# Rebuilding the first mixer: interleaved preparation, corner-product inversions, interleaved output projection

## The diff under test

The projection's column tiles are reordered into thirteen pairs, each pair with its own splits of weights, evacuation and share of the preparation, written between the pairs for all engines. The barriers ahead of the projection, after it and after the preparation are gone. Square root and reciprocal of the head norms are replaced by two `pow` operations on GpSimd. The convolution's taps move from GpSimd to VectorE. The inversion keeps only the two 64 x 64 diagonal blocks of each matrix for five levels and adds the corner block at the end; masked products run as fillers between the levels. The output projection's weights are loaded and split during the inversion, and its rows are written between the steps of the solve. The diff, cut to its core:

```diff
+            pairs = [(24, 25), (16, 17), (18, 19), (12, 13), (14, 15), (20, 21), (22, 23),
+                     (4, 5), (8, 9), (6, 7), (10, 11), (0, 1), (2, 3)]
-            proj_T(lambda i, s, u: cols_dyn(w_in, i, s, u), 12, ...)
-            proj_T(..., 1, lambda i, s: pT[:, 24:26, 2:PITCH])
-            end_phase()
+            def pair_products(s):
+                @block.tensor
+                def _(pe):
+                    pe.wait_ge(pt_read, R0 + s + 1)
+                    for u in range(2):
+                        n = A0 + 2 * s + u
+                        pe.wait_ge(a_lo_done, n + 5)
+                        for kc in range(KC):
...
+                            for q, (wp, xp) in enumerate(PASSES):
+                                ins = pe.matmul(bank[4 + s % 2][:, u * T:u * T + T], (hi_a, lo_a)[wp][:, n % 4, w], ...)
+                        ins.then_inc(a_used, 1)
+            def split(*units):
+                @block.scalar
+                def _(act):
+                    for n in units:
+                        hi_unit(act, 0, n, AW, A0)
+                @block.vector
+                def _(dve):
+                    for n in units:
+                        lo_unit(dve, 0, n, A0)
...
+            @block.tensor
+            def _(pe):
+                pe.wait_ge(act_done, m["kk2"])
+                pe.wait_ge(act_done, m["gate"])
+                m["kksum"] = head_sums(pe, norm_buf, 6)
+            pair_products(7)
+            evacuate(6)
...
+            split(17, 18)
+            mix(6)
+            @block.vector
+            def _(dve):
...
+                dve.wait_ge(pe_done, m["kksum"])
+                for i in range(2):
+                    m["kkmax", i] = done("dve", dve.tensor_scalar(norm_buf[:, 2 * i:2 * i + 2, :], two(6 + i), 1e-24, None, ALU.max))
+            @block.gpsimd
+            def _(pool):
+                for i in range(2):
+                    pool.wait_ge(dve_done, m["kkmax", i])
+                    part = norm_buf[:, 2 * i:2 * i + 2, :]
+                    m["kknorm", i] = done("pool", pool.tensor_tensor(
+                        out=part, in0=part, in1=neg_half[:, :].unsqueeze(1).to_broadcast((P, 2, T)), op=ALU.pow))
-                m["kknorm"] = done("act", act.activation(norm_buf, norm_buf, ACT.Sqrt))
-                V(dve, dve.reciprocal(norm_buf, norm_buf))
-                V(dve, dve.tensor_tensor(kk[:, :, :], kk[:, :, :], norm_buf, ALU.mult))
...
+            pair_products(9)
+            evacuate(8)
+            split(21, 22)
+            @block.vector
+            def _(dve):
+                dve.wait_ge(act_done, m["aq"])
+                V(dve, dve.tensor_tensor(bt[:, :, :], bt[:, :, :], aa[:, :, :], ALU.mult))
+                for i in range(2):
+                    part = slice(2 * i, 2 * i + 2)
+                    dve.wait_ge(pool_done, m["kknorm", i])
+                    V(dve, dve.tensor_tensor(kk[:, part, :], kk[:, part, :], norm_buf[:, part, :], ALU.mult))
...
+            pair_products(10)
+            evacuate(9)
+            split(23, 24)
...
+            def level_products(l, filler=None):
+                # GpSimd: ct = abT * near[l]; TensorE, per group g and head h, both 64-row halves q:
+                                ins = pe.matmul(bank[g % 2][q, h * 64:h * 64 + 64], ct[l % 2][q, g, h, :], XP[q, g, 0, h, :], ...)
+                # ScalarE copies the result to ysb; then
+                                pe.matmul(bank[2 + g][q, h * 64:h * 64 + 64], XP[q, g, 1, h, :], ysb[q, g, h, :], ...)
+                                ins = pe.matmul(bank[2 + g][q, 256 + h * 64:256 + h * 64 + 64], ysb[q, g, h, :], XP[q, g, 1, h, :], ...)
+                # VectorE adds both to XP in one operation
...
+            level_products(1, lambda: products(0, 0))
+            keep_products(0, 0)
...
+            last_level(lambda: products(1, 2))
+            keep_products(1, 2)
...
+            solve(0, (0, 0))
+            token_rows()
+            correct(0, 1)
+            state(2)
+            outputs(0, (4, 4))
+            solve(1, (5, 7))
+            group_norm(0, (4, 4))
+            out_rows(0, range(NT))
+            correct(1, 6)
+            out_rows(1, range(NT))
+            outputs(1, (7, 5))
+            group_norm(1, (7, 5))
...
+            update_x(a_used, O0 + KC + 4, 1.0)
-            end_phase()
-            out_proj(a["even_w_out"][0], 1.0)
...
-        rms_norm_to_act(0, 1, barrier=True)
+        rms_norm_to_act(0, 1)
```

More of the change, by code:

```diff
@@ new lines, in conv_rwkv @@
+            abT, a21T = (raw_b[:, n, :].rearrange("p (g h c) -> p g h c", g=4, h=4) for n in range(2))
+            ct = [z[:, :].rearrange("p (g h c) -> p g h c", g=4, h=4) for z in (ln_g, ln_b)]
+            ysb = xn[:, 0, :].rearrange("p (g h c) -> p g h c", g=4, h=4)
+            near = prow[:, :, :].rearrange("p a b -> p (a b)").rearrange("p (l c) -> p l c", l=6)
+            upper3 = hf[:, :, :].rearrange("p a b -> p (a b)")[:, 0:3 * P].rearrange("p (a c) -> p a c", a=3)
+            sgf = sg[:, :, :].rearrange("p a b -> p (a b)")
@@ new lines, in conv_rwkv @@
+            s0 = sgf[:, 0:256].rearrange("p (i d) -> p i d", i=4)
+            near0, eye, near_up = sgf[:, 256:320], sgf[:, 320:384], sgf[:, 384:448]
+            zs = xn[:, 0, 0:HALF]
+            us = xn[:, 0, HALF:D]
+            yT = norm_buf
+            heads = [(slice(64 * e, 64 * e + 64), i, slice((2 * i + e) * 64, (2 * i + e) * 64 + 64))
+                     for e in range(2) for i in range(4)]
+            tiles = [slice(c * P, c * P + P) for c in range(2)]
+            parts = [slice(0, 64), slice(64, P)]
@@ L889, in _, with weight_columns @@
+            NPAIR = len(pairs)
+            A0, AW = open_units(2 * NPAIR)
+            O0, OW = open_units(KC)
+            R0 = npt[0]
+            npt[0] += NPAIR
+            split0 = counts["xp"] - KC
+            def weight_columns(tile):
+                lo, hi = (tile * P, tile * P + P) if tile < 24 else ((3072, 3136), (3136, 3232))[tile - 24]
+                return w_in[:, lo:hi].rearrange("(k p) n -> p k n", p=P)
             @block.gpsimd
             def _(pool):
+                pool.wait_ge(xpose_done, counts["xp"])
@@ L893, in _ @@
                 pool.dma_start(w_small[0:96, 512:1024], a["rwkv_g_up"][0]).then_inc(small_loaded, 16)
[L894 to L898, removed]
-            end_phase()
[L902 to L908, removed]
+                pool.memset(pT[:, :, 0:1], 0.0)
@@ new lines, in _ @@
+                m["pads"] = done("pool", pool.memset(pT[:, :, 1:2], 0.0))
+                G(pool, pool.memset(keep, 1.0))
+                m["keep"] = done("pool", pool.memset(keep.rearrange("p (c t) -> p c t", t=P)[:, :, 0:1], 0.0))
+                pool.wait_ge(pool_done, m["keep"])
+                pool.wait_ge(consts_loaded, 16 * len(consts))
+                for z in range(2):
+                    G(pool, pool.tensor_copy(near[parts[z], :, :], level[parts[z], 0:6, parts[z]]))
+                    G(pool, pool.tensor_copy(near0[parts[z], :], level0_t[parts[z], parts[z]]))
+                    G(pool, pool.tensor_copy(eye[parts[z], :], ident[parts[z], parts[z]]))
+                    G(pool, pool.tensor_copy(near_up[parts[z], :], upper[parts[z], 0, parts[z]]))
@@ new lines, in _ @@
+                G(pool, pool.tensor_copy(upper3[:, 0:2, :], upper[:, :, :]))
+                G(pool, pool.tensor_copy(upper3[:, 2, :], upper[:, 1, :]))
+                m["masks"] = done("pool", pool.memset(abT[:, :, :, :], 0.0))
+            @block.sync
+            def _(sp):
+                for s in range(2 * NPAIR):
+                    slot = (A0 + s) % 4
+                    sp.wait_ge(a_lo_done, A0 + s + 1)
+                    src = weight_columns(pairs[s // 2][s % 2])
+                    sp.dma_start(raw_a[:, slot, :].rearrange("p (k n) -> p k n", k=KC)[:, :, 0:src.shape[2]],
+                                 src).then_inc(a_loaded[slot], 16)
+                for n in range(KC):
+                    slot = (O0 + n) % 4
+                    sp.wait_ge(a_lo_done, O0 + n + 1)
+                    sp.dma_start(raw_a[:, slot, :], w_out[n * P:n * P + P, :]).then_inc(a_loaded[slot], 16)
@@ new lines, in split, with evacuate, _ @@
+            def split(*units):
[7 more added lines that the diff above has]
+                        lo_unit(dve, 0, n, A0)
+            def evacuate(s):
+                tile = pairs[s][0]
+                @block.scalar
+                def _(act):
+                    src = two(4 + s % 2)
+                    act.wait_ge(a_used, A0 + 2 * s + 6)
+                    if tile == 4:
+                        act.wait_ge(act_done, m["exps"])
+                    ins = act.activation(pT[:, tile:tile + 2, 2:PITCH], src, ACT.Copy)
+                    if tile >= 12:
+                        for u in range(2):
+                            j = tile - 12 + u
```

(285 more changed lines are left out.)

420 lines of the change are left out of this document (207 added, 213 removed).

## What the kernel has to compute

```python
def _conv_rwkv_mixer(h, ...):
    p = h @ w_in                                   # 256 x 1024 @ 1024 x 3232
    gate_b, gate_c, h_in = split(p_conv)
    y_conv = gate_b * _short_conv(gate_c * h_in, conv_w)
    p_rwkv = p_rwkv + (_shift(p_rwkv) - p_rwkv) * mu_shift
    r, k, v, dw, da, dg = split(p_rwkv)
    decay = exp(-exp(-softplus(-(w0 + tanh(dw) @ w_up)) - 0.5))
    a = sigmoid(a0 + da @ a_up);  g = sigmoid(dg) @ g_up
    kk = heads(k * k_k)
    kk = kk * rsqrt(maximum(sum(kk * kk, -1), 1e-24))      # per head of 64
    k_h = heads(k) * (1 + (a - 1) * k_a)
    y = _rwkv7_scan(r, decay, k_h, v, -kk, kk * a)         # 8 heads of 64, 256 steps
    y = group_norm(y) + sum(r * k_h * r_k, -1) * v
    return concat([y_conv, y * g]) @ w_out
```

## The kernel as it stood

| what | value |
|---|---|
| measured, median of 3 | 2520.48 us |
| profiled execution | 2520.36 us, span 2518.5 us |
| TensorE busy | 2251.1 us (89%) |
| VectorE busy | 1622.7 us (64%) |
| ScalarE busy | 1087.7 us (43%) |
| GpSimd busy | 219.3 us (9%) |
| mean granted TensorE clock | 0.918 |
| chain that ended last | TensorE 81%, VectorE 9%, ScalarE 3%, issue 3%, GpSimd 2% |

### Its profile

How to read it: one execution, slowest core, us unless ns; L and a number is a source line. 1 busy time by engine, 2 the same in 40 slices (tenths; PEclk the granted TensorE clock), 3 DMA queues, 4 the chain that set the end, 5 groups by cost and what they waited for, 6 DMA issues and landing times.

```text
span 2518.5 us, 35424 instructions
## 1 busy us (share of the span) xinstructions
PE 2251.1 (89%) x12277; PEld 1930.4 (77%) x12277; DVE 1622.7 (64%) x2581; ACT 1087.7 (43%) x1578; POOL 219.3 (9%) x196
## 2 busy tenths in 40 slices
PE   7998859899999977899999887879998997977997
PEld 6888749678878865688888785658887886965886
DVE  6774664366767655476776745557767765476766
ACT  5553321155544435465444344545544443403442
POOL 1000345000000010100000010020002002042000
PEclk9999869699999987899999986889998998988998
DMA  7664440156656632566576541036665663604762
GB/s 225 195 189 121 118 43 8 44 166 192 182 160 190 187 85 80 168 200 184 166 200 189 144 124 64 1 101 197 194 175 158 184 192 84 193 13 141 196 193 82
DMA packets 475020, 360.79 MB, mean 143 GB/s; under 512 B 13564, under 2 KB 439944, under 8 KB 474952
## 3 DMA queue, kind: packets, MB, share of 16 engines
q1 hardware_dynamic: 470112, 344.83, 47.2%
q0 software_dynamic: 4368, 14.88, 2.6%
q10 hardware_dynamic: 472, 0.20, 0.0%
HBM read 355.67 MB, written 4.19 MB: 143 GB/s over the span
## 4 chain that ended last, share of the span: by engine, by line
PE 81%; DVE 9%; ACT 3%; issue 3%; POOL 2%; DMA 1%; POOLq 0%; ACTq 0%; DVEq 0%
PE bank L802 27%; PE bank L817 19%; PE bank L804 13%; PE bank L419 8%; PE bank L465 6%; ACT arena L1958 1%; PE bank L1169 1%; PE bank L1185 1%; DVE x_res L506 1%; DVE act_split L695 1%; DVE act_split L693 1%; PE bank L1184 1%; DVE xn L657 1%; DMA raw_a<-in_ffn_w_up 1%; DVE arena L1948 1%
## 5 line engine op out<-in xcount | busy, mean ns | idle before, releaser
L802 PE MATMUL bank<-act_split,hi_a 128*128 128x512 f32 x2816 | 1015.1, 403 | 18.8 <-DVE act_split L695 14.9
L804 PE MATMUL bank<-act_split,lo_a 128*128 128x256 f32 x2816 | 797.3, 283 | 0.0
L342 DVE TENSOR_TENSOR lo_a<-raw_a,hi_a 128x1024 fp32r<-128x1024 f32 x484 | 572.2, 1221 | 204.7 <-ACT hi_a L336 204.4
L802 PEld LDWEIGHTS bank<-act_split,hi_a 128*128 128x128 f32 x2816 | 536.6, 191 | 153.0 <-issue 16.7
L336 ACT ACTIVATE hi_a<-raw_a 128x1024 fp32r<-128x1024 f32 x484 | 500.3, 1057 | 164.0 <-PE bank L804 82.6
L804 PEld LDWEIGHTS bank<-act_split,lo_a 128*128 128x128 f32 x2816 | 539.8, 192 | 6.2
L762 DVE TENSOR_REDUCE hf<-bank 128x256 f32<-128x512 f32 x176 | 121.7, 692 | 342.1 <-PE bank L804 342.1
L731 ACT ACTIVATE hi_b<-raw_b 128x1024 fp32r<-128x1024 f32 x176 | 186.8, 1061 | 237.2 <-PE bank L817 237.2
L817 PE MATMUL bank<-lo_b,h_hi 128*128 128x512 f32 x704 | 276.2, 392 | 0.0
L817 PE MATMUL bank<-hi_b,h_hi 128*128 128x512 f32 x704 | 276.1, 392 | 0.0
L817 PE MATMUL bank<-hi_b,h_lo 128*128 128x512 f32 x704 | 274.2, 389 | 0.0
(11 more groups left out here) (371 smaller groups left out, 2409.3 us busy)
## 6 DMA issues: line engine op xcount, KB each, us to landing
raw_a<-in_ffn_w_gate SPq DMA_DIRECT2D x176, 512.0 KB, 4.9
raw_a<-in_ffn_w_up SPq DMA_DIRECT2D x176, 512.0 KB, 6.0
raw_b<-in_ffn_w_down SPq DMA_DIRECT2D x176, 512.0 KB, 3.7
raw_a<-in_hgrn_w_in SPq DMA_DIRECT2D x32, 512.0 KB, 4.5
raw_a<-in_even_w_in SPq DMA_DIRECT2D x24, 512.0 KB, 4.9
raw_a<-in_nsa_w_in SPq DMA_DIRECT2D x16, 512.0 KB, 4.6
raw_a<-in_even_w_out SPq DMA_DIRECT2D x8, 512.0 KB, 3.9
raw_a<-in_odd_w_out SPq DMA_DIRECT2D x8, 512.0 KB, 4.6
```

What stands on the lines that cost most here:

```text
L342: dve.tensor_tensor(lo_a[:, slot, :], raw_a[:, slot, :], hi_a[:, slot, :].bitcast(F32), ALU.subtract).then_inc(a_lo_done, 1)
L802: pe.matmul(parts[:, :].rearrange("p (m t) -> p m t", m=2), hi_a[:, n % 4, w], act_split[:, :, k, :], start=(k == 0), stop=False)
L804: ins = pe.matmul(parts[:, 0:T], lo_a[:, n % 4, w], act_hi[:, k, :], start=False, stop=(k == KC - 1))
```

## A guess before measuring

The prediction took one serial chain through the mixer as the bound: nearly 90 us saved, against 160 us of GpSimd powers with about 10 us of work under them, ending near 565 instead of 513; net 52 slower, 2572 us, likely 2500 to 2625.

## Measured

Slower: a run takes 3.2% more time than it did.

The changed kernel takes 2596.69 us (median of four runs, 2593.76 to 2600.68) against 2518.85 us for the kernel before on the same chip: a ratio of 1.0323, 95% interval 1.0297 to 1.035. It is slower by about 78 us.

A forecast was written before the change was run, and what follows sets the result against it.

The forecast's parts named there:

- The main cause: Head norms: two GpSimd powers of 512 elements per partition replace root and reciprocal, 80 us each, 160 the pair.
- The strongest way to the other side: Head norms: power's cost per column falls with width, a few microseconds at 512; 2430 us; faster by over 1% 0.12.
- what the rest gives back: Projections to output projection: everything in the change but the powers saves nearly 90 us, to 2430.
- the preparation hidden under the projections: Projections: almost all 57 us of preparation hide under thirteen pairs; moved low-rank products and head sums add perhaps 10.
- levels shrink from roughly 11 us to 8: Inversion: each level gets shorter by this much, which with the last level gives back 20 us.
- The third stage: Solve and output projection: most of the output projection slides under the solve; with masked products under inversion, about 25 us.

## Afterwards

### Why the prediction was right, and where its sum was off

**The main cause, as forecast.** The head norms' square root and reciprocal were replaced by two GpSimd powers of 512 elements per partition each. They take 82.17 us each, 164.3 together. The operand products and everything behind them need their result, and TensorE has no matmul for 152.8 us. With square root and reciprocal put back and all the rest of the change kept, the kernel took 2447.8 us against 2512.1 before; with the powers alone put into the kernel before it took 2667.8. So the powers cost the changed kernel 148.9 us (2596.7 - 2447.8), and everything else in it gives back 64.3 (2512.1 - 2447.8).

**Cost per column, read from narrow rows.** The prediction took 0.155 us a column from powers of 8 and 16 columns (1.658 and 2.901 us) and carried it to 512: 80 us each. It measured 82.17, and 20.79 at 128 columns. From 128 to 512 the slope is (82.17 - 20.79) / 384 = 0.160 us. The strongest way to the other side, that a wide power is cheaper per column, did not happen. An ordinary GpSimd product of 512 columns took 1.268 us in the kernel before, so the operation and not the engine's use as such is what costs. The Trainium skill, "GPSIMD Engine Reference", section "3. Performance versus the Vector engine", puts a GpSimd addition at about twice VectorE's time. This case's trace agrees for ordinary operations: 1.268 us for that product beside 0.683 for a VectorE addition of the same width. The power lies far outside that ratio: 82.17 us stand against 3.35 for VectorE's reciprocal of the same shape.

**Where the powers lie.** Forecast from 268 to 430 us, measured from 273.3 to 437.6. TensorE worked on for 16 us under them, where 10 were forecast. VectorE's wait in program order held the weight splits of the last pairs back, as said, but that was not the main loss: with the splits moved ahead of the wait, the projections ended near 296.5 us and the ratio to the kernel before stayed at 1.0331.

**The term that was mis-sized: what the rest gives back.** It was put at nearly 90 us and measured 64. By stage, in the traces of the kernel before and of the one with root and reciprocal put back; a stage ends where TensorE starts on the next one (in the kernel before the inversion is counted to 428.5 us, as in the forecast, 0.8 us ahead of that), and the last stage with TensorE's last product:

| stage | before | with the root back | forecast gain | measured gain |
|---|---|---|---|---|
| projections and preparation | 213.9 to 349.3 | 213.0 to 305.4 | 57 - 10 = 47 | 135.4 - 92.4 = 43 |
| operand products and inversion | 349.3 to 428.5 | 305.4 to 382.1 | 20 | 79.2 - 76.7 = 2.5 |
| solve and output projection | 428.5 to 512.8 | 382.1 to 449.6 | 25 | 84.3 - 67.5 = 17 |

The first, the preparation hidden under the projections, came close. The second failed, and its 2.5 us are not of the inversion: the operand products fell from 11.9 to 3.8 us, at a granted clock of 0.50 before and 1.00 after, while the inversion grew from 67.3 to 72.9 us. The step "levels shrink from roughly 11 us to 8" holds for the later levels only. In the chain of the kernel before, three levels start 10.7 us apart:

```profile
399.89 3.57 PE bank L1169 x32
...
410.61 3.57 PE bank L1169 x32
...
421.33 3.57 PE bank L1169 x32
```

TensorE's timeline in the changed kernel (start us, us, engine, line, what, idle before with the releaser) shows the first coefficient products of levels two to five (the second row belongs to level two still):

```profile
474.30 1.28 PE L1373 MATMUL bank<-arena,ln_g 64*64 64x64 f32 x32 [0.63 <-issue]
479.56 1.97 PE L1373 MATMUL bank<-arena,ln_g 64*64 64x64 f32 x32 [3.98 <-ACT xn L1381]
...
493.83 3.68 PE L1373 MATMUL bank<-arena,ln_b 64*64 64x64 f32 x64 [6.25 <-POOL ln_b L1359]
...
502.34 2.36 PE L1373 MATMUL bank<-arena,ln_g 64*64 64x64 f32 x64
...
509.26 2.36 PE L1373 MATMUL bank<-arena,ln_b 64*64 64x64 f32 x64
```

Levels three and four take 8.5 and 6.9 us, but level two takes 19.5 and level one, from 458.0 us on, 16.3. The convolution, which used to run in the preparation, now sits between the levels in the queues of other engines, and the chain of waits names it:

```profile
476.94 1.12 DVE arena L1494
478.09 1.06 ACT act_split L1499
...
489.27 1.12 DVE act_split L1506
490.43 2.66 POOL arena L1512
493.09 0.69 POOL ln_b L1359
```

ScalarE writes the convolution's high part (L1499) ahead of the copies that level two waits for; later GpSimd clears a matrix (L1512) that waits for the low part (L1506), and the coefficients of level three queue behind it. TensorE waits 4.0 and 6.3 us at these two places. In level one VectorE does 24 masked copies of some 0.44 us, and then twelve tap operations, from 466.3 to 473.3 us, ahead of the sums that end the level. Nor do all masked products hide under the inversion. In the changed kernel the last level's product ends at 522.6 us and the solve starts at 529.06; between them the last masked products and the copies that keep them run one after another:

```profile
525.09 1.06 DVE arena L1473 x2
526.19 1.22 PE bank L1461 x4
527.41 0.45 PE bank L1463 x4
527.96 1.06 DVE arena L1473 x2
529.06 3.68 PE bank L1580 x16
```

Together that eats the shorter levels. No run moved the convolution or the masked products out again, so their shares are read from the traces and not shown by experiment.

The third stage gave 17 us in place of 25. With the root back TensorE is busy in 62.5 of its 67.5 us, at a mean granted clock of 0.77; what kept it from the forecast was not looked into further.

In the changed kernel itself the powers ended 7.6 us later than forecast, operand products and inversion took 76.1 us where 65 were forecast, and solve and output projection 67.4 where 55 were forecast. So the mixer ended at 596.5 instead of 565 us. The rest of the kernel was some 10 us shorter than before in the traces (1995.7 us after the mixer's last product, 2005.7 before), and the total came to 2597 us (2594 in the traced run) instead of 2572, inside the range. Most of those 10 us lie in the next mixer, whose code the change leaves as it was: from one residual update to the next it took 154.2 us in the kernel before and 153.4 with the powers alone, at granted clocks of 0.80 and 0.81, and 147.2 in the changed kernel and 146.9 with the root back, at 0.86 and 0.87. So a part of what the rebuilding gives back may lie outside the mixer, which by itself is 62 us shorter with the root back (236.6 us in place of 298.9); why the clock differs in the next mixer no run shows.

### What to carry to other kernels

Before an operation is moved to an idle engine, its cost per column on that engine should be read from the narrowest and the widest row that the profile has, and multiplied out: here two rows of 8 and 16 columns gave a 512-column time within 3%. An idle engine hides work only as long as something else is ready; when every later product needs the result, its whole length lands on the chain, and moving waits about helps by no more than the work that is independent of it (the operand products came 9 us earlier, with powers of 164 us). A large rebuilding should be timed with each replaced operation put back by itself, since one line hid a gain of 2.5%.

### What was not expected of the hardware

The power's cost grows in a straight line over the whole range, at 0.155 to 0.160 us a column: 1.66 us at 8 columns, 2.90 at 16, 20.79 at 128, 82.17 at 512, with both operations of each run within 0.1% of each other at 512. A GpSimd power of 512 columns is 82.17 / 3.353 = 24.5 times as long as VectorE's reciprocal of that shape. With TensorE idle, the granted clock fell from 1.00 to 0.50 after 290 us. It stayed there past the first matmuls at 442 us: it was still 0.50 from 444 to 446 us, and 1.00 from 448.
